# A hybrid decoder trunk: another order of the first loads and products, and a narrow product in the second mixer's loop

## What was changed

x's first piece has 256 columns, and so has the second. The first chunk of weights is loaded in two halves on ScalarE's queue; the first three chunks are split by halves, and TensorE multiplies a half's high part before its low part is there. The six small loads (convolution weights and biases, norm parameters) move from ScalarE's queue to GpSimd's, where they wait for the fourth chunk together with the sinks and the bias table. Turns 1 to 3 of the second mixer get a narrow product between queries and keys.

```diff
+HALVED = 3
+X_PIECES = [slice(0, 2 * P), slice(2 * P, COLS)] + [slice(i * COLS, (i + 1) * COLS) for i in range(1, D // COLS)]
...
@@ SyncE
-            for c in range(KC):
-                if c < 4:
-                    load_input(c)
+            load_input(0)
+            load_input(1)
+            for c in range(1, KC):
                 load_chunk(wa, D, CH_A_KV // 4, c, c)
+                if c + 1 < len(X_PIECES):
+                    load_input(c + 1)
...
@@ GpSimd
+            gp.wait_ge(low_ready, CH_A_KV + 4)
             gp.dma_start(sinks[:, 0, :], a_sinks[0:1, :].to_broadcast([P, HEADS])).then_inc(gp_in, 16)
             gp.dma_start(relT[:, :], rel_bias.rearrange("b h -> h b"), allow_slow_non_contiguous=True).then_inc(gp_in, 16)
+            gp.dma_start(cg[0:2 * FT, :, :].rearrange("p m (a b) -> p (m a) b", b=P)[:, 0:3, :],
+                          ffn_conv_w[0].rearrange("w (t p) -> t w p", p=P)).then_inc(par_in, 16)
...
@@ ScalarE
+            first = a_w_qkv[0].rearrange("(k p) n -> p k n", p=P)[:, 0:2, D:D + COLS]
+            act.dma_start(raw[:, 0, 0:1], first[:, 0:1]).then_inc(raw_half_in, 16)
+            act.dma_start(raw[:, 0, 1:2], first[:, 1:2]).then_inc(raw_in[0], 16)
             act.wait_ge(ident_ready, 1)
             load_table(ACT.Copy)
+            def split_half(c, a):
+                if c == 0 and a == 0:
+                    act.wait_ge(raw_half_in, 16)
+                else:
+                    act.wait_ge(raw_in[c], 16)
+                act.activation(w_hi[:, c, a], raw[:, c, a], ACT.Copy).then_inc(high_ready if a else half_high, 1)
...
-            xt_evacuate(0, 0, 0, 0)
-            split(0, 0)
+            act.wait_ge(x0_turned, 1)
+            act.activation(xhs[0][:, 0, :], ps[:, FIRST_BANK, 0:SEQ], ACT.Copy).then_inc(x0_high, 1)
+            split_half(0, 0)
+            act.wait_ge(xt_turned, 1)
+            act.activation(xhs[0][:, 1, :], ps[:, X_BANK, SEQ:2 * SEQ], ACT.Copy).then_inc(xt_high, 1)
+            split_half(0, 1)
             xt_evacuate(0, 0, 0, 1)
-            for c in range(1, AHEAD):
-                split(0, c)
-
-            act.dma_start(cg[0:2 * FT, :, :].rearrange("p m (a b) -> p (m a) b", b=P)[:, 0:3, :],
-                          ffn_conv_w[0].rearrange("w (t p) -> t w p", p=P)).then_inc(par_in, 16)
...
+            split(0, 1)
+            xt_evacuate(0, 0, 0, 2)
+            split(0, 2)
             mixer_a()
...
@@ TensorE (VectorE's low parts are halved in the same way)
+            def halved_product(k):
+                c, a = k // 2, k % 2
+                for lh, w, x_sem, x_count, w_sem in ((xhs[0], w_hi, xt_high, c + 1, high_ready if a else half_high),
+                                                     (xls[0], w_hi, xt_low, c + 1, None),
+                                                     (xhs[0], w_lo, None, 0, low_ready if a else half_low)):
...
+            def first_group():
+                keep_clock(1.3, 2)
+                xt_turn(0, 0)
+                keep_clock(0.4, 2)
...
+                for k in range(KT):
+                    c = k // 2
+                    if c < HALVED:
+                        last = halved_product(k)
+                    else:
+                        if k % 2 == 0:
+                            pe.wait_ge(xt_low, c + 1)
+                            pe.wait_ge(low_ready, CH_A_KV + c + 1)
+                        last = product(0, TURN_A_KV, k, KT, xhs[0], xls[0], c % RING)
+                    if k % 2 == 1:
+                        last.then_inc(chunks_used, 1)
+                    if k == 0:
+                        xt_turn(0, 1)
+                    if k % 2 == 1 and k // 2 + 2 < KC:
+                        xt_turn(0, k // 2 + 2)
...
-                for k in group(0, TURN_A_KV, CH_A_KV // 4, 0, xhs[0], xls[0], before=x_ready(0)):
-                    x_next(0, k)
+                first_group()
...
@@ TensorE, mixer_b, turn
+                    if not first:
+                        narrow_product()
                     for k in turned_group(1, n + t1, b4, KC):
```

More of the change, by code:

```diff
@@ L212, in trunk @@
         raw_in = [sem(f"raw_in{i}") for i in range(RING)]
-        res_in = [sem(f"res_in{i}") for i in range(4)]
+        res_in = [sem(f"res_in{i}") for i in range(len(X_PIECES))]
+        raw_half_in = sem("raw_half_in")
+        half_high = sem("half_high")
+        half_low = sem("half_low")
+        x0_turned = sem("x0_turned")
+        x0_high = sem("x0_high")
+        x0_low = sem("x0_low")
         par_in = sem("par_in")
@@ L312, in load_input @@
             def load_input(i):
-                sp.dma_start(res[:, :, i * COLS:(i + 1) * COLS],
-                             x[0].rearrange("(m p) d -> p m d", p=P)[:, :, i * COLS:(i + 1) * COLS]).then_inc(res_in[i], 16)
+                sp.dma_start(res[:, :, X_PIECES[i]], x[0].rearrange("(m p) d -> p m d", p=P)[:, :, X_PIECES[i]]).then_inc(res_in[i], 16)
             def load_chunk(w, col, b4, loc, c):
@@ L364, in _ @@
                              pattern=[[-1, P]], channel_multiplier=1).then_inc(ident_ready, 1)
+            gp.wait_ge(low_ready, CH_A_KV + 4)
             gp.dma_start(sinks[:, 0, :], a_sinks[0:1, :].to_broadcast([P, HEADS])).then_inc(gp_in, 16)
             gp.dma_start(relT[:, :], rel_bias.rearrange("b h -> h b"), allow_slow_non_contiguous=True).then_inc(gp_in, 16)
+            gp.dma_start(cg[0:2 * FT, :, :].rearrange("p m (a b) -> p (m a) b", b=P)[:, 0:3, :],
+                          ffn_conv_w[0].rearrange("w (t p) -> t w p", p=P)).then_inc(par_in, 16)
+            gp.dma_start(cg[0:2 * FT, :, :].rearrange("p m (a b) -> p (m a) b", b=P)[:, 4:7, :],
+                          ffn_conv_w[1].rearrange("w (t p) -> t w p", p=P)).then_inc(par_in, 16)
+            for l in range(DEPTH):
+                gp.dma_start(cg[0:2 * FT, :, :].rearrange("p m (a b) -> p (m a) b", b=P)[:, 4 * l + 3, :],
+                              ffn_conv_b[l].rearrange("(t p) -> t p", p=P)).then_inc(par_in, 16)
+            for i, src in enumerate((ln_g, ln_b)):
+                gp.dma_start(cu[64 * i:64 * i + 64, 0, 0:P], src.rearrange("l s (k p) -> (l s k) p", p=P)).then_inc(par_in, 16)
             own.link(gp.memset(reld[:, :], MASKED))
@@ L481, in load_table @@
                 own.link(act.activation(warm[:, :], ident[:, 0:1], func))
+            first = a_w_qkv[0].rearrange("(k p) n -> p k n", p=P)[:, 0:2, D:D + COLS]
+            act.dma_start(raw[:, 0, 0:1], first[:, 0:1]).then_inc(raw_half_in, 16)
+            act.dma_start(raw[:, 0, 1:2], first[:, 1:2]).then_inc(raw_in[0], 16)
             act.wait_ge(ident_ready, 1)
             load_table(ACT.Copy)
+            def split_half(c, a):
[4 more added lines that the diff above has]
+                act.activation(w_hi[:, c, a], raw[:, c, a], ACT.Copy).then_inc(high_ready if a else half_high, 1)
             def split(b4, loc):
                 if isinstance(b4, int) and 4 * b4 + loc >= CH_END:
+                    return
+                if isinstance(b4, int) and 4 * b4 + loc < HALVED:
+                    split_half(loc, 0)
+                    split_half(loc, 1)
                     return
@@ L617, in mixer_a @@
                 for k in slots(CH_A_KV // 4, 0):
-                    if k % 2 == 0 and k // 2 + 2 < KC:
-                        xt_evacuate(0, 0, 0, k // 2 + 2)
+                    if k % 2 == 0 and k // 2 + 3 < KC:
+                        xt_evacuate(0, 0, 0, k // 2 + 3)
                 for k in slots(CH_A_Q // 4, 0):
@@ L734, in mlp @@
                 split_run(b4, 3 * FC + AHEAD, FC - AHEAD)
-            xt_evacuate(0, 0, 0, 0)
-            split(0, 0)
-            xt_evacuate(0, 0, 0, 1)
-            for c in range(1, AHEAD):
-                split(0, c)
-            act.dma_start(cg[0:2 * FT, :, :].rearrange("p m (a b) -> p (m a) b", b=P)[:, 0:3, :],
-                          ffn_conv_w[0].rearrange("w (t p) -> t w p", p=P)).then_inc(par_in, 16)
[L745 to L751, removed]
+            act.wait_ge(x0_turned, 1)
[4 more added lines that the diff above has]
+            split_half(0, 1)
+            xt_evacuate(0, 0, 0, 1)
+            split(0, 1)
+            xt_evacuate(0, 0, 0, 2)
+            split(0, 2)
             mixer_a()
@@ L785, in split, with split_half @@
                 dve.tensor_tensor(w_lo[:, s], raw[:, s], w_hi[:, s].bitcast(FP32), ALU.subtract).then_inc(low_ready, 1)
+            def split_half(c, a):
+                if a:
+                    dve.wait_ge(high_ready, c + 1)
+                else:
+                    dve.wait_ge(half_high, c + 1)
+                dve.tensor_tensor(w_lo[:, c, a], raw[:, c, a], w_hi[:, c, a].bitcast(FP32), ALU.subtract)\
+                   .then_inc(low_ready if a else half_low, 1)
             def slots(b4, loc0, nk=KT, after_norm=False):
@@ L1178, in mlp @@
                 return residual((n - 1) % 2, (t0, t1)[(n - 1) % 2] + (n - 1) // 2, CH_DOWN[l] + n * FC, n - 1, pieces, 3 * l + 3)
-            xt_evacuate(0, 0, 0, 0)
```

(48 more changed lines are left out.)

## What the kernel has to compute

```python
# layer 0: w_qkv 2048 x 2560 (32 query heads, 4 key/value heads of 64)
x = layer_norm(ALPHA * x + swa_sink_attention(x, a_w_qkv, a_w_o, a_sinks, rel_bias))
x = layer_norm(ALPHA * x + conv_ffn(x, ffn_w_up[0], ffn_conv_w[0], ffn_conv_b[0], ffn_w_down[0]))
# layer 1: w_qkvf 2048 x 6176 (32 heads of 64 for q, k and v, and 32 decay columns)
x = layer_norm(ALPHA * x + forgetting_attention(x, b_w_qkvf, b_f_bias, b_w_o))
x = layer_norm(ALPHA * x + conv_ffn(x, ffn_w_up[1], ...))
def conv_ffn(x, w_up, conv_w, conv_b, w_down):
    h = causal_depthwise_conv3(x @ w_up, conv_w) + conv_b      # 2 x 5632 columns
    return (silu(h[..., :5632]) * h[..., 5632:]) @ w_down
```

## Where the time went without the edit

| what | us |
|---|---|
| time, median of 3 | 2172.72 |
| time of the profiled execution | 2173.5 |
| its span | 2171.7 |
| TensorE busy (PE) | 2155.0 |
| VectorE busy (DVE) | 1328.6 |
| ScalarE busy (ACT) | 1040.1 |
| first transposes of x start | 5.72 |
| first product starts | 9.84 |
| ScalarE issues the six small loads | 13.16 to 16.21 |
| end of the first group | about 37.0 |
| GpSimd zeroes the key buffer (memset kz) | 16.28 to 18.11 |
| attention's last transposes in turn 1 of layer 1 (four, one record) | start at 1117.80 |

### Its profile

How to read it: one execution, slowest core, us unless ns; L and a number is a source line. 1 busy time by engine, 2 the same in 40 slices (tenths; PEclk the granted TensorE clock), 3 DMA queues, 4 the chain that set the end, 5 groups by cost and what they waited for, 6 DMA issues and landing times.

```text
span 2171.7 us, 40938 instructions
## 1 busy us (share of the span) xinstructions
PE 2155.0 (99%) x15301; PEld 2004.8 (92%) x15301; DVE 1328.6 (61%) x1813; ACT 1040.1 (48%) x1381; POOL 214.1 (10%) x207
## 2 busy tenths in 40 slices
PE   9999999999999999999999999999999999999998
PEld 7998899999999988888899998889999999988887
DVE  5566577666666654446665665676666666655554
ACT  4554465554555443335444444355555555544432
POOL 2000002320000000000241330002121000000000
PEclk9999999999999999999999999999999999999999
DMA  8445656766666665565564654557776666666663
GB/s 265 153 145 165 195 156 204 209 206 194 192 194 191 194 192 193 193 194 158 192 194 142 218 182 146 174 172 203 203 208 196 192 193 193 193 213 193 193 193 125
DMA packets 206968, 407.69 MB, mean 188 GB/s; under 512 B 12748, under 2 KB 13644, under 8 KB 206764
## 3 DMA queue, kind: packets, MB, share of 16 engines
q1 hardware_dynamic: 199680, 384.87, 58.6%
q0 software_dynamic: 5728, 20.32, 3.0%
q10 hardware_dynamic: 1484, 1.48, 0.2%
HBM read 404.44 MB, written 2.18 MB: 187 GB/s over the span
## 4 chain that ended last, share of the span: by engine, by line
PE 96%; DVE 2%; ACT 1%; DMA 0%; issue 0%; SPq 0%; ACTq 0%; DVEq 0%
PE ps L1236 19%; PE ps L1239 18%; PE ps L1238 18%; PE ps L1218 12%; PE ps L1219 12%; PE ps L1220 12%; PE ps L1371 1%; PE ps L1378 1%; PE ps L1389 1%; PE ps L1390 1%; PE ps L1370 1%; PE ps L1388 0%; DMA raw<-in_a_w_qkv_dram 0%; DVE cg L831 0%; PE ps L1397 0%; PE ps L1320 0%
## 5 line engine op out<-in xcount | busy, mean ns | idle before, releaser
L785 DVE TENSOR_TENSOR w_lo<-raw,w_hi 128x1024 fp32r<-128x1024 f32 x728 | 917.9, 1267 | 621.0 <-ACT w_hi L493 618.6
L493 ACT ACTIVATE w_hi<-raw 128x1024 fp32r<-128x1024 f32 x728 | 771.9, 1061 | 938.4 <-PE ps L1239 521.4
L1236 PE MATMUL ps<-xh,w_lo 128*128 128x256 f32 x3572 | 998.5, 280 | 2.5 <-DVE xl L827 1.8
L1239 PE MATMUL ps<-xh,w_hi 128*128 128x256 f32 x3572 | 988.7, 277 | 0.0
L1238 PE MATMUL ps<-xl,w_hi 128*128 128x256 f32 x3572 | 988.6, 277 | 0.0
L1236 PEld LDWEIGHTS ps<-xh,w_lo 128*128 128x128 f32 x3572 | 671.0, 188 | 5.4 <-DVE xl L827 3.2
L1239 PEld LDWEIGHTS ps<-xh,w_hi 128*128 128x128 f32 x3572 | 671.9, 188 | 0.0
L1238 PEld LDWEIGHTS ps<-xl,w_hi 128*128 128x128 f32 x3572 | 671.0, 188 | 0.4
L1220 PE MATMUL ps<-w_hi,hid_h 128*128 128x512 f32 x704 | 273.9, 389 | 0.0
L1219 PE MATMUL ps<-w_hi,hid_l 128*128 128x512 f32 x704 | 273.9, 389 | 0.0
L1218 PE MATMUL ps<-w_lo,hid_h 128*128 128x512 f32 x704 | 273.9, 389 | 0.0
(11 more groups left out here) (178 smaller groups left out, 1515.5 us busy)
## 6 DMA issues: line engine op xcount, KB each, us to landing
raw<-in_ffn_w_up_dram SPq DMA_DIRECT2D x352, 512.0 KB, 3.7
raw<-in_ffn_w_down_dram SPq DMA_DIRECT2D x176, 512.0 KB, 4.7
raw<-in_b_w_qkvf_dram SPq DMA_DIRECT2D x96, 512.0 KB, 4.4
raw<-in_a_w_qkv_dram SPq DMA_DIRECT2D x40, 512.0 KB, 4.2
raw<-in_a_w_o_dram SPq DMA_DIRECT2D x32, 512.0 KB, 4.6
raw<-in_b_w_o_dram SPq DMA_DIRECT2D x32, 512.0 KB, 4.8
bias<-rel_by_distance POOLq DMA_DIRECT2D x4, 1024.0 KB, 6.6
bias<-minus_cumulated_decay POOLq DMA_DIRECT2D x4, 1024.0 KB, 6.7
```

Source lines behind the costliest of these rows:

```text
L493: act.activation(w_hi[:, loc % RING], raw[:, loc % RING], ACT.Copy).then_inc(high_ready, 1)
L785: dve.tensor_tensor(w_lo[:, s], raw[:, s], w_hi[:, s].bitcast(FP32), ALU.subtract).then_inc(low_ready, 1)
L1236: pe.matmul(o, w_lo[:, slot, k % 2, cols], xh[:, k, :], start=(k == 0 and j % 2 == 0), stop=False, skip_group_check=True)
L1239: last = pe.matmul(o, w_hi[:, slot, k % 2, cols], xh[:, k, :], start=False, stop=(k == KT - 1), skip_group_check=True)
```

## Timing with the edit

The kernel needs nearly the same time, 0.26% less.

The changed kernel took 2166.84 us (median of 10 runs, 2166.16 to 2167.23) against 2172.56 us before (10 runs, 2171.84 to 2173.23): 5.7 us less, ratio 0.9974, 95% interval 0.9964 to 0.9983. On a second chip it took 2167.06 us against 2173.28 us, 6.2 us less, ratio 0.9974, 0.9965 to 0.9983. Its span in the profile is 2164.9 us, 6.8 us under that of before; the profiled execution of before (2173.5 us) was 0.9 us above its median.

What follows compares the result with a forecast made beforehand. TensorE was taken to bound the kernel, busy for 2155.0 of 2171.7 us. 2172.7 - 4.2 (opening) - 2.2 (pace) = 2166.3 us; the prediction was 2166.5 us, 8 in 10 between 2164.6 and 2169.4.

Steps and rivals of the forecast that it cites:

- The opening's gain: Start of the kernel, up to the first group's end: less standing still of TensorE gains 4.2 us (3 to 5.2).
- The first product: Opening, TensorE: the first product was to start at 6.5 us, where it started at 9.84 us before.
- The fourth chunk: Opening: to begin at 17 to 18.5 us, 22.2 before, set by the last load and its two splits (1.06, 1.23 us).
- ScalarE's issuing of six small loads as the hold-up: Opening: ScalarE issued these from 13.16 us, resuming x at 16.26, ahead of the third chunk's first product at 18.86.
- The clock will dip again: Opening: the clock, granted at 0.66 between 10 and 15 us, dips again, since TensorE is still starved early.
- 0.75 us a turn from the narrow product: Second mixer's keys, three turns: 192 starts x 4.5 ns less 0.11 us for the product; 2.2 us in all.
- The risk, GpSimd late with the key buffer: Opening: GpSimd zeroes it at about 36 us; 10 us more would starve TensorE at the key copies, giving about 2175 us.

## Review

### Why the prediction was right in its sum, and where its steps missed

The main cause of the 5.7 us is that TensorE gets to work earlier and at the full clock: in the profiles the first group, keys and values of the first layer, ended at 32.65 us in place of 37.00, 4.35 us. The rest is the pace of the keys in the second mixer's loop, 2.23 us over three turns. Together they are 6.6 of the 6.8 us by which the profiled executions differ; the times show 5.7 us, and 6.2 on a second chip, and the profiled execution of before was 0.9 us above its median. By the times, the opening's changes alone won 2.9 us (0.7 to 4.6 by the interval) and the loop's narrow products alone 1.5 us (an interval that holds no change).

Three rows of TensorE's timeline before the change, on which two of the points rest:

```profile
13.58 0.63 PE L1219 MATMUL ps<-w_hi,xl 128*128 128x512 f32 x1
...
14.01 0.63 PE L1220 MATMUL ps<-w_hi,xh 128*128 128x512 f32 x1
...
18.18 0.40 PE L1220 MATMUL ps<-w_hi,xh 128*128 128x512 f32 x1
```

- **The opening's gain (4.2 us forecast): right in size, 4.35 us, and partly by luck.** The first product was expected at 6.5 us and came at 6.69. The fourth chunk was expected at 17 to 18.5 us in place of 22.2, set by its load and two splits; it came at 16.78, right after transposes on TensorE, with its low part done at 16.63. Loads did not hold it up. About 1 us of this lead was lost again up to the group's end. Two of the reasons behind the 4.2 us were wrong, as the next two points show, so the closeness of the number says little for them.
- **ScalarE's issuing of six small loads as the hold-up: wrong.** The prediction put 3 us of issuing ahead of the third chunk, as ScalarE resumed its work only behind it. With these loads moved to GpSimd, and the sinks' and the bias table's loads delayed as in the changed kernel, the first group ended only 0.53 us earlier (36.47 us) and the kernel took 2172.43 us against 2172.68. TensorE had been working without a break from 9.84 us, part of it at a low clock; its last product ahead of the third chunk started at 18.18 us, so it would have been ready for that chunk (18.86 us) only about 0.45 us sooner. Two chains ended almost together, and only the last one showed as a wait.
- **"The clock will dip again": wrong, and the clock is about 1.6 us of the opening's gain.** Before, TensorE paused for 2.15 us ahead of its first product, and the granted clock was 0.66 of full speed between 10 and 15 us, with products 430 ns apart (13.58 to 14.01 us) in place of 229: the lower of the two levels, 1.2 GHz. After the change the pause is 0.49 us, behind a filler product of the change's own, and the clock is 1.00 in that stretch. With the small loads moved and four filler products in the pause, and none of the other parts of the change, the clock stayed at 1.00, the first group ended at 34.41 us and the kernel took 2170.40 us against 2172.68. Taken in this order, from one profile each, the 4.35 us are 0.53 (loads moved), 2.06 (pause filled) and 1.76 (what is left: x's first piece, the first chunk in halves, high parts first, which no run took apart). Of the 2.06 us, 1.63 were won between the first product and the third chunk, at the full clock; 0.44 came with a first product that stood earlier for another reason, as x was split sooner in that execution.
- **0.75 us a turn from the narrow product: right.** 0.73, 0.77 and 0.73 us in the three turns. The product alone, in the kernel before, brought the keys to 113 ns as well, with a time of 2171.22 us against 2172.68. In all nine profiled turns with the product the stretch from attention's last transposes to the values took 23.70 to 23.74 us, in all fifteen without it 24.47.
- **The risk, GpSimd late with the key buffer: did not come.** It was expected to be zeroed at about 36 us; it was done at 30.91, and the key copies began at 36.27, after TensorE's transposes. The load of the bias table, for which GpSimd waited 6.4 us before, cost it no wait now: it landed 4.6 us after its issue, where it took 7.5 before, and GpSimd was issuing the other loads meanwhile.
- **What the sum left out:** pace elsewhere. The opening without the loop's narrow product gained 2.9 us by its times, not 4.3; in its profile the first query group ran at 118 ns a start and gave back 1 us. In the changed kernel's two profiles most of that group ran at 113 ns. Such differences come without any edit: with the narrow products alone added, the profile won 0.75 us between the first group's end and attention's last transposes in turn 1 of the loop, ahead of the first product that was added.

The Trainium skill, TensorE: Matmul & The Clock Gate, section "Wait — 56ns, not 53.3ns?", gives the distance of successive matmuls as N / 1.2 GHz cold and N / 2.4 GHz plus about 2.5 ns warm. The 430 ns at 512 columns agree with its cold figure of 426.7 ns; for 256 columns warm an estimate by that section of the Trainium skill is 109.2 ns, where the trace has 113.3 or 117.8, and the measurement decides.

### What to carry to other kernels

When the last wait ahead of an instruction is named, look what TensorE itself was doing up to then: a chain that ends 0.5 us earlier caps what removing the wait can bring. A pause of TensorE can cost more than its own length: here the granted clock fell soon behind a pause of 2.2 us, and with the pause filled the next 8.55 us of work took 6.92. So try filling short pauses at the start, and check the clock by stretches. And where one engine is busy for 99% of the span, compare the distance between starts in stages with the same shapes; 4.5 ns in 118 over 576 starts was worth 2.2 us.

### What was not expected of the hardware

Products of one shape ran at one of two distances, 113.3 or 117.8 ns at 256 columns, at the full granted clock and with no wait, and kept it for a whole group. Transposes often came where it changed, in both directions: before the change, three stretches from 1015.32, 1018.59 and 1021.76 us ran at 118, 114 and 118 ns, with transposes between. The same code could run at either distance in two executions. A 32-column product amid a group running at 118 ns moved it to 113 ns in all nine profiled turns of the second mixer that had one, and in the MLP before the change (at 303.18 us); set right behind transposes, in the first layer, it stood where the pace went the other way, from 113.5 ns to 118 for the next 47 starts. What decides it is open.
